# Expert results added back by weighted 0/1 products instead of stored and gathered through DRAM

**Trace summary.** The page is one execution under the profiler, slowest core; times in us unless marked ns, Lnnn a source line. Parts: engine busy times, 40 slices in busy tenths (PEclk is TensorE's granted clock), DMA queues, the critical chain, the costliest instruction groups (busy, mean ns, idle before and its releaser), DMA issues.

```text
span 1847.4 us, 24946 instructions
## 1 busy us (share of the span) xinstructions
PE 1742.3 (94%) x9874; PEld 1073.5 (58%) x9874; DVE 821.3 (44%) x1896; ACT 441.8 (24%) x954; POOL 118.8 (6%) x160
## 2 busy tenths in 40 slices
PE   6999999999999998999889999999999999799986
PEld 3445656588877683333335556666888877433332
DVE  1296464465543353111133965635655445411113
ACT  3311334343100121101043124433421112211102
POOL 0000201000000021000020021000000002100002
PEclk8999999999999998999989999999999999899998
DMA  9672192331466668999971312313313336899995
GB/s 403 228 280 93 54 399 97 114 138 72 174 261 228 260 280 342 421 420 424 426 281 73 144 55 94 141 61 114 114 69 118 109 138 251 343 421 422 423 425 213
DMA packets 57749, 421.34 MB, mean 228 GB/s; under 512 B 7088, under 2 KB 8256, under 8 KB 33568
## 3 DMA queue, kind: packets, MB, share of 16 engines
q1 hardware_dynamic: 40032, 369.36, 50.4%
q0 software_dynamic: 9632, 33.07, 4.9%
q10 hardware_dynamic: 7968, 17.31, 2.4%
HBM read 386.12 MB, written 31.49 MB: 226 GB/s over the span
## 4 chain that ended last, share of the span: by engine, by line
PE 80%; DMA 14%; DVE 3%; issue 1%; ACT 1%; SPq 0%; POOL 0%; DVEq 0%
PE psum L962 19%; PE psum L1239 19%; PE psum L1228 9%; DMA ring<-we_in 8%; PE psum L1415 7%; PE psum L965 7%; DMA ytok<-we_in 3%; PE psum L1447 3%; PE psum L882 2%; DMA ring<-wch_in 2%; PE psum L940 1%; PE psum L1422 1%; PE psum L1314 1%; PE psum L1193 1%; PE psum L1058 1%
## 5 line engine op out<-in xcount | busy, mean ns | idle before, releaser
L962 PE MATMUL psum<-hT,ring 128*128 128x384 f32 x1088 | 363.9, 489 | 0.1
L962 PEld LDWEIGHTS psum<-hT,ring 128*128 128x128 f32 x1088 | 202.9, 190 | 141.2 <-issue 12.4
L1228 PE MATMUL psum<-pc,ring 128*128 128x384 f32 x512 | 175.7, 486 | 0.0
L1239 PE MATMUL psum<-hT,ring 128*128 128x192 f32 x768 | 143.0, 329 | 1.8 <-ACT vals L1621 1.8
L2750 DVE TENSOR_TENSOR ytok<-pc,psum 128x256 f32<-128x256 f32 (+1 forms) x32 | 14.5, 455 | 286.9 <-ACT pc L1920 286.9
L1239 PEld LDWEIGHTS psum<-hT,ring 128*128 128x128 f32 x768 | 126.1, 190 | 18.6 <-issue 9.6
L2121 DVE SCALAR_TENSOR_TENSOR pc<-pc,par 128x384 f32<-128x384 f32 x240 | 127.2, 610 | 0.0
L965 PE MATMUL psum<-ring,hT 128*128 128x512 f32 x288 | 125.2, 593 | 0.0
L1228 PEld LDWEIGHTS psum<-pc,ring 128*128 128x128 f32 x512 | 94.4, 190 | 51.9
L1415 PE MATMUL psum<-ring,scr 128*64 128x512 f32 x384 | 91.9, 634 | 18.6 <-DMA ring<-we_in 14.4
L1617 ACT ACTIVATE pc<-psum 128x384 f32<-128x384 f32 x72 | 35.3, 491 | 292.2 <-PE psum L962 292.2
(11 more groups left out here) (449 smaller groups left out, 2561.3 us busy)
## 6 DMA issues: line engine op xcount, KB each, us to landing
ring<-we_in SPq DMA_DIRECT2D x32, 2048.0 KB, 28.0
pc<-we_in SPq DMA_DIRECT2D x28, 2048.0 KB, 26.9
ring<-wch_in SPq DMA_DIRECT2D x18, 2048.0 KB, 8.2
ring<-wgate_in SPq DMA_DIRECT2D x16, 2048.0 KB, 8.3
ring<-wmod_in SPq DMA_DIRECT2D x18, 1024.0 KB, 6.2
pc<-wmod_in SPq DMA_DIRECT2D x24, 768.0 KB, 7.7
ring<-wbr_in SPq DMA_DIRECT2D x16, 1024.0 KB, 4.9
late_room<-we_in SPq DMA_DIRECT2D x10, 1536.0 KB, 26.4
```

The source lines that it names most:

```text
L962: mm = pe.matmul(F[:, 0:T], wv[:, k, n * P:(n + 1) * P], hT[:, k, :], start=k == 0, stop=k == KD - 1)
L1228: mm = pe.matmul(bank(7)[:, 0:T], wv[:, c, (n % 4) * P:(n % 4 + 1) * P], pc[:, MERGE_SLOT[i], c, :], start=c == 0, stop=c == 3)
L1239: mm = pe.matmul(to, weights[:, k, :], tokens[:, k, :], start=opens and k == 0, stop=k == 3, skip_group_check=True)
```

**Starting point.**

- median of 3 runs: 1851.46 us (1849.49 to 1853.06)
- the profiled execution's own time: 1849.1 us
- its span: 1847.4 us
- mean granted TensorE clock: 0.978
- TensorE busy: 1742.3 us, 94%
- VectorE, ScalarE, GpSimd busy: 44%, 24%, 6%
- moved by DMA: 421.34 MB, mean 228 GB/s

**Computes.**

```python
def _hier_moe(h, p):
    ...
    w_all = (g_sel[..., None] * w_loc[..., None, :]).astype(h.dtype)
    y = jnp.zeros_like(h)
    for gi in range(N_GROUPS):
        a = jnp.einsum('bsd,edf->bsef', h, p['w_e1'][gi])
        b = jnp.einsum('bsd,edf->bsef', h, p['w_e3'][gi])
        y = y + jnp.einsum('bsef,efd->bsd', jax.nn.silu(a) * b * w_all[:, :, gi, :, None], p['w_e2'][gi])
    return y
...
    x = x + g2 * _hier_moe(h, p)
```

**Change tried.** The results of all places go back to `xT` as the last two did before. Places are grouped: two of 64 rows, or one of 96, ten groups in a layer. VectorE makes for each group a matrix of tokens by rows that holds a token's weight at its row and 0 elsewhere, TensorE turns it, ScalarE copies it to SBUF. The eight products of a group, 128 (or 96) rows by 384 tokens each, stand inside `hidden` of the place two behind the group's last, one behind the two input products of each chunk; VectorE adds each to `xT`. The last group stands at the end of the layer, as before. The stores to `ys_d`, its zeroing, the gathers, their weighting and the 24 transposes of the sums are gone. The wide places move (`RANK_AT`): the 64-row places between them then stand in twos, and the first weights of the next layer no longer wait for the gathers.

```diff
-RANK_AT = (3, 4, 5, 6, 7, 0, 8, 1, 9, 2, 10, 11, 12)
+RANK_AT = (3, 4, 5, 6, 0, 7, 8, 1, 9, 10, 2, 11, 12)
...
+def _groups():
+
+    groups, i = [], 0
+    while i < NE:
+        n = 1 if wide(i) else 2
+        groups.append(tuple(range(i, i + n)))
+        i += n
+    return groups
+
+
+TAIL_BANKS = (0, 1, 2, 3, 4, 6, 7, 0)
+GROUPS = _groups()
+GROUP_OF = {i: (g, j) for g, some in enumerate(GROUPS) for j, i in enumerate(some)}
+GROUP_AT = {some[-1] + 2: g for g, some in enumerate(GROUPS[:-1])}
+
+
+def products_to(g):
+
+    return KD * (g + 1)
+
+
+def wide_before(i):
+
+    return max((j for j in range(i) if wide(j)), default=None)
 
 
 def rows_loaded(i):
...
         x_h = scr[:, 0:KD * CAP].rearrange("p (k n) -> p k n", k=KD)
-        x_y = [scr[0:CAP, KD * CAP + i * D:KD * CAP + (i + 1) * D] for i in range(2)]
-        x_pair = scr[:, KD * CAP:KD * CAP + D]
+        x_y = [scr[:, KD * CAP + i * D:KD * CAP + (i + 1) * D] for i in range(2)]
+        x_pair = x_y[(len(GROUPS) - 1) % 2]
+        place_room = scr[:, 2816:2816 + NF_SORT * NF_SORT].rearrange("p (a b) -> p a b", a=NF_SORT)
...
                         else:
-                            sp.wait_ge(mix_ready.sem, mix_ready.at(l - 1, NT))
+                            sp.wait_ge(out_done.sem, out_done.at(l - 1, out_done.per_layer))
...
                     sp.wait_ge(xab_done.sem, xab_done.at(l, NE + HALVED))
-                    sp.wait_ge(back_in[NT - 1].sem, back_in[NT - 1].at(l, 32))
...
                     mm.then_inc(xt_done.sem, 1)
+
+                def turn_pick(g):
+                    rows_ = P if len(GROUPS[g]) == 2 else CAP
+                    pe.wait_ge(pick_ready.sem, pick_ready.at(l, g + 2))
+                    if g:
+                        pe.wait_ge(out_used.sem, out_used.at(l, KD + products_to(g - 1)))
+                    for t in range(NT):
+                        mm = pe.transpose(bank(7)[0:rows_, tok(t)], last_pick[:, t * P:t * P + rows_], ident)
+                    mm.then_inc(pick_turned.sem, 1)
+
+                def back_product(g, n, to):
+                    some = GROUPS[g]
+                    rows_ = P if len(some) == 2 else CAP
+                    if n == 0:
+                        pe.wait_ge(pickT_ready.sem, pickT_ready.at(l, g + 1))
+                        last = parts_to(NE - 1) + 2 if some[-1] == NE - 1 else parts_to(some[-1] + 1)
+                        pe.wait_ge(xy_ready.sem, xy_ready.at(l, last))
+                    if n >= 2 and some[-1] < NE - 1:
+                        pe.wait_ge(out_used.sem, out_used.at(l, KD * (g + 1) + n - 1))
+                    if n == KD - 1 and some[-1] == NE - 1:
+                        pe.wait_ge(out_used.sem, out_used.at(l, KD * (g + 1) + 1))
+                    pe.matmul(bank(to)[:, 0:T], x_y[g % 2][0:rows_, n * P:(n + 1) * P], last_pickT[0:rows_], start=True,
+                              stop=True, skip_group_check=True).then_inc(out_done.sem, 1)
 
                 def hidden(e):
...
                         ks = range(half * KD // 2, (half + 1) * KD // 2) if e < HALVED else range(KD)
                         for k in ks:
                             mm = big(k)
+                            if e in GROUP_AT:
+                                back_product(GROUP_AT[e], k, 6 + k % 2)
                         for k in ks if wide(e) else ():
...
                         for c in range(P // size):
-                            mm = pe.matmul(bank(5 + n)[size * c:size * c + size, 0:width], x_gT[:, f, lo:lo + size],
+                            mm = pe.matmul(bank((5, 1)[n])[size * c:size * c + size, 0:width], x_gT[:, f, lo:lo + size],
                                            pieces[2 * f + c * width // 512][:, c * width % 512:c * width % 512 + width], start=f == 0, stop=f == 3,
...
-                    if e == 0:
-                        pe.wait_ge(pick_ready.sem, pick_ready.at(l, 2))
-                        for t in range(NT):
-                            mm = pe.transpose(bank(7)[:, tok(t)], last_pick[:, tok(t)], ident)
-                        mm.then_inc(rank_done.sem, 1)
+                    if e + 1 in GROUP_AT:
+                        turn_pick(GROUP_AT[e + 1])
...
-
+                turn_pick(len(GROUPS) - 1)
                 project(NE - 1, 0)
-                for t in range(2):
-                    pe.wait_ge(mix_ready.sem, mix_ready.at(l, t + 1))
-                    for n in range(KD - 2):
-                        turn_back(n, t)
-                pe.wait_ge(mix_ready.sem, mix_ready.at(l, NT))
                 for n in range(KD):
-                    pe.wait_ge(xy_ready.sem, xy_ready.at(l, parts_to(NE - 1) + 1 + n // 4))
-                    for t in range(0 if n >= KD - 2 else 2, NT):
-                        turn_back(n, t)
-                    pe.matmul(back_bank(n)[:, 0:T], x_pair[:, n * P:(n + 1) * P], last_pickT, start=False, stop=True,
-                              skip_group_check=True).then_inc(out_done.sem, 1)
+                    back_product(len(GROUPS) - 1, n, TAIL_BANKS[n])
 
                 for n in range(1 + POOL_SQUARES, KD - 1):
...
 
+                def copy_pick(g):
+                    rows_ = P if len(GROUPS[g]) == 2 else CAP
+                    ac.wait_ge(pick_turned.sem, pick_turned.at(l, g + 1))
+                    ac.activation(last_pickT[0:rows_], bank(7)[0:rows_, 0:T], ACT.Copy).then_inc(pickT_ready.sem, 1)
+
...
-
-                def store_rows(i):
-                    ac.wait_ge(xy_ready.sem, xy_ready.at(l, parts_to(i + 1)))
-                    rows_ = CAP if wide(i) else BIG
-                    ac.dma_start(ys_d[bass.ds(first_of.get(i, i) * CAP, rows_), :], x_y[i % 2][0:rows_])\
-                      .then_inc(y_stored[i % 2].sem, 16)
 
                 ac.wait_ge(slot_ready.sem, slot_ready.at(l, 2))
...
-                    if e == 0:
-                        ac.wait_ge(rank_done.sem, rank_done.at(l, 3))
-                        ac.activation(last_pickT, bank(7)[:, 0:T], ACT.Copy).then_inc(ht_copied.sem, 1)
-                    if 1 <= e < NE - 1:
-                        store_rows(e - 1)
-                for s in y_stored:
-                    ac.wait_ge(s.sem, s.at(l, s.per_layer))
-                def scale_back(t):
-                    ac.wait_ge(back_in[t].sem, back_in[t].at(l, 32))
-                    ac.activation(y_a[t], y_a[t], ACT.Identity, scale=rt[:, 91 + t:92 + t]).then_inc(scaled_back.sem, 1)
-
-                scale_back(0)
-                scale_back(1)
+                    if e + 1 in GROUP_AT:
+                        copy_pick(GROUP_AT[e + 1])
+                copy_pick(len(GROUPS) - 1)
                 ac.wait_ge(xy_done.sem, xy_done.at(l, parts_to(NE)))
                 for c in range(2):
                     ac.activation(x_pair[BIG:P, c * W:(c + 1) * W], bank(5)[BIG * c:BIG * c + BIG, :], ACT.Copy)\
                       .then_inc(xy_ready.sem, 1)
-                scale_back(2)
             square_chunks(DEPTH, 0)
 
 
...
                 step(ve.tensor_tensor(rw[:, :, :], rw[:, :, :], rmul[:, :, :], ALU.add))
                 chain.settle()
-                step(beyond(rmul))
-                chain.settle()
-                for i in range(2):
-                    step(ve.tensor_scalar(last_ones[:, i, FREE.start:FREE.stop], rank, float(RANK_AT[i - 2]), None, ALU.is_equal))
-                chain.settle()
-                of_last = [last_ones[:, i:i + 1, :].to_broadcast([P, NT, NE]) for i in range(2)]
-                for i in range(2):
-                    step(ve.tensor_tensor(rmul[:, :, :], rmul[:, :, :], of_last[i], ALU.max))
-                    chain.settle()
-
-                for k, w in enumerate((w1, w2)):
-                    step(ve.tensor_tensor(sel[:, :, :], rmul[:, :, :], one_of[k][:, :, :], ALU.mult))
-                    chain.settle()
-                    step(ve.tensor_reduce(gden, sel[:, :, :], AX.X, ALU.add))
-                    chain.settle()
-                    step(ve.tensor_scalar(gden, gden, 0.0, None, ALU.is_equal))
-                    chain.settle()
-                    step(ve.tensor_tensor(w, w, gden, ALU.mult))
-                    chain.settle()
                 ve.tensor_scalar(spill[0:1, 0:1], rt[0:1, 180:181], float(BIG), None, ALU.is_gt)\
                   .then_inc(spill_known.sem, 1)
-                for k in range(2):
-                    slots = rt[:, 146 + 3 * k:149 + 3 * k].rearrange("p (t a) -> p t a", t=NT)
...
-                        step(ve.tensor_tensor(sel[:, :, :], one_of[k][:, :, :], of_last[i], ALU.mult))
+                step(ve.tensor_tensor(pairs, along(rank), down(cc("rank_at")), ALU.is_equal))
+                chain.settle()
+                for c, of in enumerate((rk, rw)):
+                    for t in range(NT):
+                        step(ve.tensor_tensor(place_room, pairs, along(of[:, t, FREE.start:FREE.stop]), ALU.mult))
                         chain.settle()
```

(143 more changed lines are left out.)

**Estimate beforehand.** It took TensorE to become the bound of the expert stage: 33 us less 3.5 in each of two layers, plus small waits, minus vanishing slow-clock stretches, about +57 us, giving 1908 us, range 1888 to 1926.

**After the run.** The kernel now needs 5.5% more time.

The changed kernel takes 1951.97 us (median of 4 runs, 1949.86 to 1955.2) against 1850.47 us before: 101.5 us more, ratio 1.0548, 95% interval 1.0529 to 1.0567. The forecast was 1908 us, range 1888 to 1926: the direction was right, the size was not.

What follows compares the result with a forecast made beforehand.

Steps and rivals of the forecast that it cites:

- Who sets the pace: Expert stage: DMA moves over 420 GB/s with TensorE nearly as full; after the change the stage becomes TensorE's alone.
- some 18 us of slack in a layer: Expert stage: TensorE's estimated room in a layer, counting waits for weights and the lower clock after each, about 18 us.
- The price of a product: Expert stage: one added product costs about 0.67 us of TensorE, from two records taking 0.81 us and four 1.49 us.
- term of 48 us in a layer: Expert stage: nine groups of eight products, 72 at about 0.67 us each, add 48 us of TensorE work.
- 48 + 4 - 18 is 34, where it has 33: Expert stage: products 48 us, turning nine matrices about 4 us, slack 18 us; the stage grows by about 33 us.
- What the removed parts bring: Stores, gathers and zeroing: their removal relieves DMA, which no longer sets the pace, so buys nothing beyond the slack counted.
- 3.5 us of shorter tail: Layer's end: no wait for gathered sums; 3.2 us saved, perhaps 4 in the first layer, entered as 3.5 us.
- a few small waits without a size: New copies and matrices: a few small waits added to the sum, set against slow-clock stretches that vanish; no size given.
- The rival forecast of 1828 us: Expert stage: DMA paces throughout, products hide in its waits, removed stores and shorter tail count: 1828 us; faster chance 0.05.

**Why the forecast had the direction and missed the size.**

**Main cause.** The kernel became 101.5 us slower because 144 products were put into a stage in which TensorE was nearly full. They cost about 125 us (63.4 us in the first layer by the trace of a run without them, 61.4 us in the second by the time of a run without them there), and the rest of the change, with its removed stores, gathers and waits, gives back about 23 us. The products add 139 us to TensorE's work (18 times, the input products of a place with a group's products between them last 14.72 us and not 7.02); they cost less because without them TensorE waits for weights again, 6.1 us in the first layer. Each product takes 1.0 us of the engine: 0.65 us to move 384 columns in two records, and 0.35 us because its 128 output columns stand between input products of 64, so that the shape in which the array is used changes before and after it. With the products cut into two halves of 64 columns, and nothing else changed, the kernel took 1908.2 us instead of 1952.0; with two products behind every four input products, half as many changes of shape, 1925.8 us.

**Who sets the pace: right.** The forecast said that TensorE, with some 18 us of slack in a layer, would take over from DMA. After the change no wait for weights is left in the first layer's expert stage (before: 12.9 us in all), and DMA's share sinks to 0.73 and 0.47 in its last 100 us.

**The price of a product: the step that failed.** The forecast took 0.67 us from products that stand in a row of their own kind. That is right where they do: the eight products at the end of the layer take 5.40 us. Inside the expert stage the step from one chunk's four input records to the next chunk's grew from 0.88 to 1.85 us. The forecast's term of 48 us in a layer measured 9 x 7.70 = 69.3 us. (48 + 4 - 18 is 34, where it has 33; that is no matter here.) With 69.3 in place of 48 its own sum is 2 x (69.3 + 4 - 18 - 3.5) = 104 us, against 101.5 us measured. The run with halves, which keeps one shape until the turns that follow the last product, makes each of these 18 stretches 2.54 us shorter, 46 us in all, and took 44 us less; that is the distance between 1952 us and the forecast of 1908 us. Putting it down to the waits on VectorE's additions would be wrong: the halves kept every one of these waits and stepped at 1.50 us, and halving the moved tokens took 0.32 us from the step and left the fixed part. In the trace an addition is over 2.0 us before the product that must wait for it.

**It could have been read before.** The trace of the kernel before has the same passages, where rows are turned between two groups of products of 64 columns:

```profile
783.99 7.09 PE L1415 MATMUL psum<-ring,scr 128*64 128x512 f32 x32
791.01 0.66 PE L1400 MATMUL psum<-cst,pc 128*128 128x128 f32 x4
791.60 2.79 PE L1447 MATMUL psum<-vals,mva 128*64 128x512 f32 x12
```

Each row gives its start and duration. Input products of 64 columns run in pairs, one every 0.43 us, so 16 pairs are 6.86 us, and the turns begin 7.02 us after the first: 0.16 us more. Four records that move 128 columns are a quarter of 0.43 us each, together 0.43 us, and the next products begin 0.59 us after the first of them: another 0.16 us. The two gaps, one on the way in and one on the way out, are 0.32 of the 0.35 us that the forecast left out.

**What the removed parts bring: right for this kernel, with its size near.** The forecast counted 18 us of slack and 3.5 us of shorter tail in a layer against the added work. Measured in the first layer: nine stretches of input products longer by 7.70 us make 69.3 us, nine turned matrices of 0.42 us (time of three turns between their neighbours) make 3.8 us, the new wait for the last matrix 2.5 us, together 75.6 us, and the layer ends 52.0 us later, so 23.6 us were absorbed or given back, against 21.5 us. The tail itself became 3.6 us shorter (11.2 to 7.6 us from the last copy to the last addition), as forecast at 3.2 us. The new 2.5 us wait, TensorE for the last 0/1 matrix that VectorE makes behind another copy, stands in the forecast only as one of a few small waits without a size.

**The rival forecast of 1828 us.** It said that the products would hide in waits for DMA. They did not. But without the products the first layer ends 11.4 us earlier than before, twice which is the 23 us that this rival counted, and its last weights come 7.4 us sooner. That fits stores that took time from DMA's loads; but the wide places were moved by the same change, and the two were not tried apart. With TensorE as the pace this could not show.

**Left open.** What fills the gap on the way in (0.15 us) and that on the way out (0.20 us) was not tried: an array that must run empty, a load of weights that can't run ahead over the change of shape, or both. With the products in halves their loads are recorded 0.42 us ahead of a product, with whole products at its beginning. The run without any product tells of the first layer alone.

**What to carry to other kernels.**

Price an added product in the place where it will stand: read from the trace the time from the start of its neighbour before to that of its neighbour after, and look for a place where the same two shapes already meet. Between products that use 64 output columns, put products of 64 output columns, or gather the wide ones in a row. In a stage where TensorE waits little, each product that replaces a DMA transfer costs nearly its full time, here about 125 of 139 us.

**What the runs showed of the hardware.**

A full-width product between products of 64 columns costs 0.35 us in fixed time at a granted clock of 1.00, 0.15 us before it and 0.20 us after it, with 384 columns moved as with 192. Two products of 64 output columns and 384 moved columns on the two halves of the array take 0.65 us together, as long as one of 128. The Trainium skill, "TensorEngine Tiling (Array Packing)", "Key Properties", has tiles that work in parallel; the trace agrees, with four records in 0.65 us.
